# Modulation units placed anew among the projections, and V and state units split by halves

## The diff under test

The order of the stream changes: three mod2 units instead of four stand between q and o 0, the first one behind wkT 0, and wkT 3 is one unit of mod2 less behind; the others are spread anew to unit 12. The second part of the tables is loaded behind o 0 instead of ahead of wkT 3. VectorE's calls of `mod_units` are regrouped: one unit ahead of the gates instead of two, units 1 and 2 behind `row3` and ahead of the copies to `mT`, each later call one unit ahead, and unit 12 behind V/state unit 2 instead of 5. `ho` is made tile by tile, the latent part on VectorE and the context part on ScalarE, and the first q unit waits tile by tile; `mod_row` is copied in halves and transposed into another bank. In `MIXED`, hi, lo, and the waits of TensorE go by halves of a unit, and a half of a `v_hi` buffer is given back by `v_half_done`.

```diff
--- before.py
+++ after.py
@@ -82,13 +82,13 @@
             STREAM.append(("mod2", mods[n]))
 
 
-among([("q", i) for i in range(4)] + [("wkT", i) for i in range(4)] + [("o", 0)], {3: 0, 4: 1, 5: 2, 8: 3})
-among([("o", i) for i in range(1, 8)], {0: 4, 2: 5, 4: 6, 6: 7})
-among([("wf", i) for i in range(4)], {0: 8, 2: 9})
+among([("q", i) for i in range(4)] + [("wkT", i) for i in range(4)] + [("o", 0)], {4: 0, 6: 1, 8: 2})
+among([("o", i) for i in range(1, 8)], {0: 3, 1: 4, 3: 5, 5: 6, 6: 7})
+among([("wf", i) for i in range(4)], {1: 8, 3: 9})
 among([("ga", 0)] + [("wb", i) for i in range(4)], {2: 10})
 among([("ga", i) for i in range(1, 4)], {1: 11})
 MIXED = [u for h in range(H) for u in (("wv", 2 * h), ("C", h), ("wv", 2 * h + 1))]
-among(MIXED, {3: 12})
+among(MIXED, {1: 12})
 among([("gb", i) for i in range(4)] + [("wa", i) for i in range(KD)], {1: 13, 3: 14, 4: 15})
 STREAM += [("wk_own", 0)]
 FFN_IN, FFN_OUT = 2 * KF * KD // UT_, KF * KD // UT_
@@ -320,6 +320,7 @@
         smalls_in, tables_in, xo_in, crow_in = (
             sem(n) for n in ("smalls_in", "tables_in", "xo_in", "crow_in"))
         xT_done, xT_ok, mod_row_ok, modT_done = sem("xT_done"), sem("xT_ok"), sem("mod_row_ok"), sem("modT_done")
+        ho_ctx_ok = sem("ho_ctx_ok")
         c_done, y_stored = sem("c_done"), sem("y_stored")
         pad_ok, crow_ok, mod2_used, scratch_ok = (sem(n) for n in ("pad_ok", "crow_ok", "mod2_used", "scratch_ok"))
         v_hi_ok, v_lo_ok, hc_hi_ok, hc_lo_ok = (sem(n) for n in ("v_hi_ok", "v_lo_ok", "hc_hi_ok", "hc_lo_ok"))
@@ -354,6 +355,7 @@
             sem(n) for n in ("hi_ok", "lo_ok", "tr_done", "fhi_ok", "flo_ok", "x1_ok", "out_done"))
         g2_ok, g2T_done, g2_sb_ok, g2_stored, g2_in, ln_in, rs_ok = (
             sem(n) for n in ("g2_ok", "g2T_done", "g2_sb_ok", "g2_stored", "g2_in", "ln_in", "rs_ok"))
+        v_half_done = sem("v_half_done")
         m_ok, dve, pool_step, stored = sem("m_ok"), sem("dve"), sem("pool_step"), sem("stored")
 
         BANK_U = (0, 1, 2, 4, 5, 6, 0, 1)
@@ -369,8 +371,6 @@
         blocks = lambda bank, n, w: psum[:, bank, 0:n * w].rearrange("p (n t) -> p n t", n=n)
         tiles = lambda bank, n: blocks(bank, n, TP)[:, :, 0:T]
         per_head = lambda ap: ap.rearrange("p (h t) -> p h t", h=H)
-        sc1 = lambda g: mod[:, KD:2 * KD, g:g + 1]
-        sh1 = lambda g: mod[:, 0:KD, g:g + 1]
         block = ctx.enter_context(nc.Block())
 
         @block.sync
@@ -398,9 +398,9 @@
             sp.dma_start(xo[:], x_own).then_inc(xo_in, 16)
             load_units(5, 16)
             first_ffn = UNIT["ffn_in", 0]
-            load_units(16, UNIT["wkT", 3])
+            load_units(16, UNIT["mod2", 2])
             sp.dma_start(table_sb[:, rows_end_at:table_w], tables[:, rows_end_at:table_w]).then_inc(tables_in, 16)
-            load_units(UNIT["wkT", 3], len(STREAM))
+            load_units(UNIT["mod2", 2], len(STREAM))
 
             for half in range(2):
                 sp.wait_ge(y_ok, half + 1)
@@ -423,6 +423,18 @@
                 for n, (w, x) in enumerate(pairs):
                     ins = mm(out, w, x, start=n == 0, stop=n == len(pairs) - 1)
                 return ins
+
+            def first_q_tiles(outs):
+
+                w = unit("q", 0)
+                for r in range(2):
+                    for k in range(KD):
+                        if r == 0:
+                            pe.wait_ge(ho_ok, k + 1)
+                            pe.wait_ge(ho_ctx_ok, k + 1)
+                        ins = mm(outs[r][:, 0:T], w[:, r * D + k * P:r * D + (k + 1) * P], ho[:, k, :], start=k == 0,
+                                 stop=k == KD - 1)
+                ins.then_inc(unit_done, 1)
 
             def two_tiles(name, i, outs, x):
 
@@ -505,14 +517,14 @@
             group(lat2(row), [(ones[:], e_l[:, s, :]) for s in range(LT)])
             group(ctx2(row), [(ones[:], e_c)]).then_inc(pos_done, 1)
             mod_rows(5, MOD1)
-            pe.wait_ge(mod_row_ok, 1)
             for c in range(4):
-                ins = nc.tensor.transpose(psum[:, 7, c * P:(c + 1) * P], mod_row[:, c * P:(c + 1) * P], ident)
+                pe.wait_ge(mod_row_ok, c // 2 + 1)
+                ins = nc.tensor.transpose(psum[:, 6, c * P:(c + 1) * P], mod_row[:, c * P:(c + 1) * P], ident)
             ins.then_inc(modT_done, 1)
 
             pe.wait_ge(xT_ok, 2 * ST)
-            pe.wait_ge(ho_ok, 2)
-            for i in range(H):
+            first_q_tiles(half((4, 5), 0))
+            for i in range(1, H):
                 two_tiles("q", i, half((4, 5), i), lambda k: wide(ho, k))
 
 
@@ -679,8 +691,11 @@
                 if n == 0:
                     pe.wait_ge(px_read, 8)
                     pe.wait_ge(hc_lo_ok, 1)
-                pe.wait_ge(v_lo_ok, n + 1)
                 for r in range(4):
+                    if r % 2 == 0:
+                        pe.wait_ge(v_lo_ok, 2 * n + r // 2 + 1)
+                    if r == 2:
+                        ins.then_inc(v_half_done, 1)
                     cols = slice(r * DV, (r + 1) * DV)
                     hi, lo = v_hi[n % 3][:, cols], ring_lo[:, UNIT[name, i] % RING, cols]
                     if name == "C":
@@ -817,9 +832,14 @@
                 A(xe[:, a:e, :, :].rearrange("p k f t -> p k (f t)"), blocks(BANK_POS[b], e - a, 2 * UN), ACT.Copy).then_inc(xe_read, 1)
 
             act.wait_ge(unit_done, USED["mod", MOD1 - 1])
-            A(mod_row[:], psum[:, 7, :], ACT.Copy).then_inc(mod_row_ok, 1)
-
-            act.wait_ge(mod_ok, 2)
+            for c in (slice(0, 2 * P), slice(2 * P, 4 * P)):
+                A(mod_row[:, c], psum[:, 7, c], ACT.Copy).then_inc(mod_row_ok, 1)
+
+            act.wait_ge(xo_in, 16)
+            act.wait_ge(mod_ok, 1)
+            for k in range(KD):
+                A(ho[:, k, own[1]], xo[:, k, own[1]], ACT.Identity, bias=mod[:, k, 1:2],
+                  scale=mod[:, KD + k, 1:2]).then_inc(ho_ctx_ok, 1)
             act.wait_ge(xT_ok, 2 * ST)
             for k in range(KD):
                 A(hc_ctx[:, k, :], hc_ctx[:, k, :], ACT.Identity, bias=mod[:, k, 1:2],
@@ -911,9 +931,11 @@
                 act.wait_ge(unit_in[u % RING], 16 * (u // RING + 1))
                 if n == 0:
                     act.wait_ge(pc_ok, ST)
-                if n >= 3:
-                    act.wait_ge(unit_done, USED[MIXED[n - 3]])
-                A(v_hi[n % 3][:], ring[:, u % RING, :], ACT.Copy).then_inc(v_hi_ok, 1)
+                for b in range(2):
+                    cols = slice(b * D, (b + 1) * D)
+                    if n >= 3:
+                        act.wait_ge(v_half_done, n - 2) if b == 0 else act.wait_ge(unit_done, USED[MIXED[n - 3]])
+                    A(v_hi[n % 3][:, cols], ring[:, u % RING, cols], ACT.Copy).then_inc(v_hi_ok, 1)
 
             for n in range(3):
                 mixed_hi(n)
@@ -978,7 +1000,7 @@
 
             pool.wait_ge(xe_read, 3)
             pool.wait_ge(erow_ok, 1)
-            pool.wait_ge(mod_ok, 2)
+            pool.wait_ge(mod_ok, 1)
             step = 0
             for k in range(KD):
                 for g in range(2):
@@ -1065,20 +1087,18 @@
                             ins.then_inc(scratch_ok, 1)
                 ins.then_inc(used, 1)
 
+            first_sc = sml("bmod")[:, KD:2 * KD]
+            chain(V.tensor_scalar(first_sc, first_sc, 1.0, None, ALU.add))
+            v.wait_ge(xo_in, 16)
             v.wait_ge(modT_done, 1)
             across = lambda ap: ap.rearrange("p (j c) -> p c j", j=4)
             V.tensor_tensor(mod[:, 0:2 * KD, :].rearrange("p (j c) g -> p c j g", j=4),
-                            psum[:, 7, :].rearrange("p (c j x) -> p c j x", c=4, j=4)[:, :, :, 0:2],
+                            psum[:, 6, :].rearrange("p (c j x) -> p c j x", c=4, j=4)[:, :, :, 0:2],
                             across(sml("bmod")[:, 0:2 * KD]).unsqueeze(3).broadcast_to([P, 4, 4, 2]), ALU.add).then_inc(mod_ok, 1)
             v.wait_ge(mod_ok, 1)
-            V.tensor_scalar(mod[:, KD:2 * KD, :], mod[:, KD:2 * KD, :], 1.0, None, ALU.add).then_inc(mod_ok, 1)
-            v.wait_ge(mod_ok, 2)
-            v.wait_ge(xo_in, 16)
-            for g in range(2):
-                ins = V.tensor_tensor(ho[:, :, own[g]], xo[:, :, own[g]], wide(sc1(g), g), ALU.mult)
-            chain(ins)
-            for g in range(2):
-                V.tensor_tensor(ho[:, :, own[g]], ho[:, :, own[g]], wide(sh1(g), g), ALU.add).then_inc(ho_ok, 1)
+            for k in range(KD):
+                V.tensor_scalar(ho[:, k, own[0]], xo[:, k, own[0]], mod[:, KD + k, 0:1], mod[:, k, 0:1], ALU.mult,
+                                ALU.add).then_inc(ho_ok, 1)
             v.wait_ge(pos_done, 4)
             V.tensor_copy(erow[:].rearrange("p f t -> p (f t)"), psum[:, 3, 0:2 * UN]).then_inc(erow_ok, 1)
             v.wait_ge(xT_ok, 2 * ST)
@@ -1091,9 +1111,9 @@
                 if first == 0:
                     v.wait_ge(crow_ok, 1)
                 for i in range(first, end):
```

(29 more changed lines are left out.)

## The computation

```python
def trunk_layer(x, mod, l, p, init, fourier_fn):
    sh1, sc1, g1, sh2, sc2, g2 = jnp.split(mod, 6, axis=-1)   # mod = silu(c) @ w_mod + b_mod
    h = x * (1 + sc1) + sh1
    out, finals = mixer(h, l, p, init, fourier_fn)
    x = layer_norm(ALPHA * x + g1 * out, ln_gain0, ln_bias0)
    h2 = x * (1 + sc2) + sh2
    a, u = jnp.split(h2 @ w_ffn_in, 2, axis=-1)
    f = (jax.nn.silu(a) * u) @ w_ffn_out
    return layer_norm(ALPHA * x + g2 * f, ln_gain1, ln_bias1), finals

# in mixer, for each head and both directions (chunks left out):
#   q, k, v, o, gates, uf, ga, gb = split(h @ w_in)
#   S = (q k^T) * w,  num = S v + inter * (C q),  h_m = num / max(|den|, exp(-m))
#   y_a = (norm(h_m) * gain * sigmoid(o)) @ w_branch_a,  y_b = fourier(uf) @ w_branch_b
#   out = (sigmoid(ga) * y_a + sigmoid(gb) * y_b) @ w_out
#   new state: C, n, m after the last context token of each direction
```

## The kernel as it stood

| | |
|---|---|
| time, median of 3 runs | 416.57 us (415.76 to 429.24) |
| the profiled execution: its own time, its span | 418.63 us, 416.8 us (core 3; all cores 409.9 to 416.8 us) |
| PE busy | 381.8 us, 92% of the span |
| DVE (VectorE) busy | 285.8 us, 69% |
| ACT (ScalarE) busy | 161.0 us, 39% |
| DMA | 127.33 MB, mean 305 GB/s |
| ring<-in_w_mod: time from issue to landing | 22.6 us, 1024 KB each |
| ring<-in_w_wv, the same | 10.7 us |
| ring<-in_w_ffn_out, the same | 22.0 us |

### One profiled run, no edit

One profiled execution on the slowest core, in us unless ns is written; L12 is line 12 of the kernel. 1 busy time (PEld: TensorE's weight loads), 2 busy tenths in 40 slices (PEclk: granted clock), 3 DMA queues, 4 the chain that ended last, 5 costly groups with the idle time before them and its releaser, 6 DMA issues.

```text
span 416.8 us, 5903 instructions; the slowest of 8 cores (409.9 to 416.8 us)
## 1 busy us (share of the span) xinstructions
PE 381.8 (92%) x2439; PEld 304.0 (73%) x2439; DVE 285.8 (69%) x402; ACT 161.0 (39%) x210; POOL 39.2 (9%) x59
## 2 busy tenths in 40 slices
PE   4968799699999999999996999999999989999992
PEld 1845398698899979989863579999666556665651
DVE  1000337634699979878759767745998999887785
ACT  3500302510084020237245430004657667676560
POOL 0000199200000000000000000000001900000000
PEclk9995899989999999999998899999999999999997
DMA  7999999994699999999997999999999999999921
GB/s 194 322 334 332 340 332 329 337 337 177 203 324 344 325 340 340 317 329 344 333 325 251 314 338 339 317 312 329 315 342 331 316 334 318 335 343 338 355 104 31
DMA packets 18719, 127.33 MB, mean 305 GB/s; under 512 B 2226, under 2 KB 2514, under 8 KB 3940
## 3 DMA queue, kind: packets, MB, share of 16 engines
q1 hardware_dynamic: 17908, 124.12, 89.4%
q0 software_dynamic: 784, 2.84, 2.4%
HBM read 126.08 MB, written 0.87 MB: 305 GB/s over the span
## 4 chain that ended last, share of the span: by engine, by line
PE 58%; DMA 21%; DVE 12%; issue 4%; ACT 2%; SPq 2%; DVEq 0%; ACTq 0%
PE psum L447 22%; PE psum L424 11%; PE psum L669 8%; PE psum L671 7%; PE psum L670 7%; DMA ring<-in_w_wkT 7%; DMA ring<-in_w_mod 6%; DMA ring<-in_w_ffn_out 5%; DMA ring<-in_w_wf 3%; DVE ring_lo L1310 3%; DVE modj L1062 2%; PE psum L491 2%; ACT w_hi L937 1%; DVE ring L1062 1%; SPq L388 1%
## 5 line engine op out<-in xcount | busy, mean ns | idle before, releaser
L1310 DVE TENSOR_TENSOR ring_lo<-ring,w_hi 128x2048 fp32r<-128x2048 f32 (+1 forms) x40 | 88.0, 2214 | 19.7 <-ACT w_hi L937 18.5
L937 ACT ACTIVATE w_hi<-ring 128x2048 fp32r<-128x2048 f32 (+1 forms) x40 | 71.2, 1788 | 55.2 <-PE psum L447 23.9
L447 PE MATMUL psum<-ho,ring 128*128 128x112 f32 (+1 forms) x640 | 72.6, 275 | 2.4 <-issue 2.4
L447 PEld LDWEIGHTS psum<-ho,ring 128*128 128x128 f32 x640 | 72.2, 192 | 2.9 <-issue 2.6
L1062 DVE SCALAR_TENSOR_TENSOR modj<-ring,crow 128x1024 f32<-128x1024 f32 x32 | 39.4, 1232 | 7.9 <-DMA ring<-in_w_mod 7.8
L1062 DVE SCALAR_TENSOR_TENSOR ring<-ring,crow 128x1024 f32<-128x1024 f32 x32 | 39.0, 1220 | 0.0
L669 PE MATMUL psum<-w_hi,h_hi 128*80 128x512 f32 x88 | 35.3, 401 | 1.3 <-DVE ring_lo L1310 1.3
L671 PE MATMUL psum<-w_hi,h_lo 128*80 128x512 f32 x88 | 34.6, 394 | 0.0
L670 PE MATMUL psum<-ring_lo,h_hi 128*80 128x512 f32 x88 | 34.5, 392 | 0.0
L1250 DVE TENSOR_TENSOR ring_lo<-ring,v_hi 128x2048 fp32r<-128x2048 f32 x12 | 27.2, 2283 | 10.2 <-ACT v_hi L916 10.2
L916 ACT ACTIVATE v_hi<-ring 128x2048 fp32r<-128x2048 f32 x12 | 22.8, 1915 | 21.1 <-PE psum L671 21.1
(11 more groups left out here) (258 smaller groups left out, 588.7 us busy)
## 6 DMA issues: line engine op xcount, KB each, us to landing
ring<-in_w_mod SPq DMA_DIRECT2D x24, 1024.0 KB, 22.6
ring<-in_w_ffn_in SPq DMA_DIRECT2D x22, 1024.0 KB, 19.7
ring<-in_w_ffn_out SPq DMA_DIRECT2D x11, 1024.0 KB, 22.0
ring<-in_w_o SPq DMA_DIRECT2D x8, 1024.0 KB, 21.7
ring<-in_w_wv SPq DMA_DIRECT2D x8, 1024.0 KB, 10.7
ring<-in_w_wa SPq DMA_DIRECT2D x8, 1024.0 KB, 10.7
ring<-in_w_q SPq DMA_DIRECT2D x4, 1024.0 KB, 33.3
ring<-in_w_wkT SPq DMA_DIRECT2D x4, 1024.0 KB, 28.8
```

Source lines behind the costliest of these rows:

```text
L447: ins = mm(out[:, 0:x.shape[1]], w, x, start=n == 0, stop=n == len(pairs) - 1)
L937: A(w_hi[n % NS][:, cols], ring[:, u % RING, cols], ACT.Copy).then_inc(hi_ok, 1)
L1310: V.tensor_tensor(ring_lo[:, slot, cols], ring[:, slot, cols], w_hi[n % NS][:, cols].bitcast(F32), ALU.subtract).then_inc(lo_ok, 1)
```

## Forecast, written ahead of the run

TensorE was taken as the bound almost everywhere the change acts, with loads following through the ring. Its terms summed to about 13 us, cut to 8 to 10 by loads holding the FFN: 407 us, range 402.5 to 412.

## Measured

The edit saved 1.4% of the run time.

The changed kernel takes 409.96 us (median of 4 runs, lowest 409.13 us); the kernel before took 416.16 us beside it. The ratio is 0.9857, 95% interval 0.981 to 0.9904: 1.4% faster, about 5.9 us.

The account below looks back on a forecast made before the run.

Parts of the forecast that it names:

- a step on the loads: At the FFN: loads then hold it, so the end moves by about 8 to 10 us, not TensorE's 13.
- the waits for wkT: TensorE's waits for the wkT units, 3.2 us, would go, as wkT 3 has less ahead and needs an older slot.
- the slow clock: TensorE's clock behind the wait for wkT, 0.95 over 32 us, would recover, worth 1.6 us.
- the gap in the loads: Load queue stood 29.3 us for a slot VectorE held, losing 8.6 us; nearly all of that would return.
- The main cause: TensorE's 3.5 us wait for the lo part behind mod2 unit 12 would go, and the lower clock behind it.
- The clock's part: TensorE's clock behind the 3.5 us wait, 0.84 over 20 us, would recover, worth 3.2 us.
- The halves: Smaller instructions from splitting units into halves would cost nothing on the path.
- The start behind one tile of `ho`: Between the transposes and the first q product, 1.8 of the 2.40 us would go.
- the ring caps the use of it: With the ring full, loads use only what TensorE gained: about 7 us, plus some 1.5 us of idle behind.
- The way to a slower kernel: Units 1 and 2 run late on VectorE, TensorE stands before the scores, loads keep their gap: about 419 us.

## Review

### Why the prediction was right, and where it was off

The kernel was forecast at 407 us within 402.5 to 412, faster by over 2% as the likelier outcome; it measured 409.96 us, 1.4% faster. The direction and the main mechanism held, the size was too large: 9.6 us forecast, about 5.9 us measured. That the forecast was not further off was in part luck. TensorE's gains had been added up to 13 us, and were cut to 8 to 10 us by a step on the loads that did not come about; two errors worked against each other. Three of the oversized terms (the waits for wkT, the slow clock, the gap in the loads) were read from one core, the slowest of the profiled run, and most of the eight cores did not show them at that size.

- **The main cause.** TensorE no longer waits 3.5 us for the lo part of a V unit, and its clock no longer falls behind that wait. The four dot products of modulation unit 12 (4.6 us on VectorE) had stood ahead of that part. The stretch of the V and state products, 43.6 to 44.9 us long before, took 38.6 us on all eight cores. With only modulation unit 12 moved from behind unit 5 to behind unit 2, the kernel took 410.09 us, ratio 0.988, which is about 5 of the 5.9 us. This step was forecast, at 3.5 us for the wait and 3.2 us for the clock. The wait was right. The clock's part was mis-sized: it had been read from the one core of eight whose mean granted clock over the stretch was 0.92 (44.9 us); the other seven were at 0.96 and took 43.6 to 44.0 us. In a run that kept the wait, with only the order of the loads and the earlier modulation units changed, one core had no drop in clock and took 42.5 us. So the drop cost 1.2 to 2.5 us.
- **The halves** were forecast to cost and bring nothing on the path. Their cost was indeed hidden, but alone they gave a ratio of 0.9924, because they shrink the same wait to 0.5 us. Beside the moved unit little of that wait is left for them. Rounding and subtracting 1024 columns took 1.06 and 1.22 us, where 2048 took 1.92 and 2.29 us. The Trainium skill, page "VectorE: DVE Perf Modes", section on the TRN2 errata, gives the fp32 `tensor_tensor` add of N columns (N + 151)/0.96 ns. That is 2291 ns at 2048 columns and, as an estimate from it, 1224 ns at 1024; the trace agrees for the subtraction, with 2292 and 1218 ns (medians).
- **The waits for wkT and the clock behind them, 3.2 and 1.6 us, were the largest mis-sized term.** They were read from the slowest core of one profiled run, which at 418.63 us was itself long: the seven runs of the same kernel that the experiments' ratios rest on took 413.85 to 416.88 us. Only two of its eight cores waited over 3 us; the others waited 0 to 1.4 us. On the two cores the granted clock was 0.98 and 0.89 from 45 to 60 us, in the q units, and 0.69 to 0.77 on the other six, which came to wkT later and found it there. The order of the stream and the regrouping on their own took all of these waits away and gave a ratio of 0.9985 (0.9949 to 1.0021), not distinguishable from no change and at most 2 us.
- **The start behind one tile of `ho`, forecast at 1.8 us.** TensorE's wait ahead of the first q product did fall from 2.4 to 1.0 us, and the distance from the start of the last modulation product to that of the first q product from 4.4 to 5.3 us to 2.8 to 3.7 us. It was given back at once: on five cores TensorE then ran at half clock for longer (granted clock 0.60 to 0.72 in 52 to 60 us; without the tile-wise start 0.87 to 1.00 on the eight cores). The whole change without this part took 409.12 us, ratio 0.9854, against 0.9857. That a start moves the clock as well was not in the forecast.
- **The loads.** That the gap near 100 us would close held: the DMA share in 83 to 115 us is 0.95 to 1.00 on the eight cores. But it had been 0.73 and 0.76 on two cores, one of them the core that the forecast was read from, and 0.84 to 0.92 on the other six, so less came back than the 8.6 us forecast. That the ring caps the use of it held as well: with the gap closed and the stall left, the share was 0.82 to 0.96 in 202 to 227 us, as before (0.84 to 0.94), and the time stayed; with the stall gone it is 0.99 to 1.01. The step that failed is that the FFN is then held by loads, so that TensorE would gain 13 us and the end only 8 to 10. Between the two profiled runs the mean of the eight cores is 10.0 us earlier at the last V product and 10.0 us earlier at the end (part of these 10.0 us is the long profiled run of before). This is not because the loads did not matter. Behind the last V product the DMA share is 1.00 in both kernels, the last weights land 154 us later (mean of the cores; 154.2 before, 154.4 after), and the kernel ends 15.4 to 16.2 us behind that landing on every core. About 51 MB were still to come at the last V product in both, so the loads had come along by all that TensorE had gained. It was TensorE's gain that was smaller than 13 us.
- **The way to a slower kernel** (units 1 and 2 too late for the copies to `mT`) did not happen: the copies began at 98.40 us, the products that need them at 99.77 us, and TensorE was busy for 31.94 of the 32 us from 83 to 115 us. The 419 us that this way was priced at had not been added up from anything measured.

Open: what the closed gap is worth beside the moved unit. Where unit 12 alone was moved, four cores stood 2.3 to 2.8 us before the FFN, since ScalarE waited for a late FFN unit ahead of the norm's square root; in the changed kernel that wait is 0.4 us on every core. The two ratios, 0.988 with the unit moved alone and 0.9854 with all but the tile-wise start, have overlapping intervals, but they share the runs of the kernel before. Set side by side, the four runs of the first took 409.99 to 410.56 us and the four of the second 408.60 to 409.48 us, 1.1 us apart on average. So the order of the stream, the regrouping and the halves are together worth about 1.1 us beside the moved unit. Which of them brings it is not shown, as no run put the gap back alone. Why the clock stays low longer behind the tile-wise start on some cores and not on others was not found either.

### What to carry to other kernels

Look for the place where a fixed block of side work (here 4.6 us on VectorE) stands ahead of a producer just as its consumer becomes fast, and move it to where the producer would wait anyway; half units are a second cure for the same stall, so do not add the two up. Price a wait by whether all cores show it: here the one that stood on all eight was worth 5 us, and the long ones on two of eight nothing that could be measured alone. A hole in the loads is no price either: here closing it moved nothing measurable while the stall behind it stood.

### What the runs showed of the hardware

- The same wait of 3.5 us was followed by a lower granted clock on seven cores and by none on the eighth core of one run; with it the stretch was 1.5 to 2.4 us longer. Shorter waits did the same: with unit 12 moved alone, waits of 2.3, 2.8 and 2.8 us ahead of the FFN were followed by a lower clock, and one of 2.4 us on another core was not.
- TensorE stayed at the lower of its two clock levels while it was busy without a hole: with the tile-wise start, core 5 was busy for all of 52 to 60 us at a mean granted clock of 0.67. The Trainium skill, page "TensorE: Matmul & The Clock Gate", part 1, says that the same kernel can show other numbers of slow products from run to run; the cores of one run differ here too, with 36.2 us on three and 40.7 to 40.9 us on five for the same work from q to the scores.
